# Branch sums moved to GpSimd, and three pieces of work moved in the order of a two-layer mixer kernel

## The diff under test

The sums of the second and third branch into MERGED2 go from VectorE to GpSimd: VectorE writes the gated product to one of four parts of X (two before), GpSimd adds it, and VectorE waits for that add before it reuses the part two branches later. ScalarE takes out the first gate unit of each step ahead of the exponentials of that step, not behind them. The subtraction for the second unit of the output projection moves from before the third branch's products to behind the fourth's last. For layer 1, the rounding of the first `c` unit moves one expert step earlier, the subtraction of the second moves from between two pieces of `normed_features` to the last expert step, and TensorE waits for that second unit only at the fifth tile.

```diff
@@ -418,6 +418,8 @@
         x_hi_ready = sem("x_hi_ready")
         x_split = sem("x_split")
         merged2_rounded = sem("merged2_rounded")
+        branch_gated = sem("branch_gated")
+        branch_added = sem("branch_added")
         merged2_split = sem("merged2_split")
         c_squares_ready = sem("c_squares_ready")
         c_rstd_ready = sem("c_rstd_ready")
@@ -893,6 +895,10 @@
         SCALE = dict(mla=MLA_DIM ** -0.5, sw=HD ** -0.5, df=32.0 ** -0.5)
         BRANCH = dict(mla=0, sb=1, sw=2, df=3)
 
+        def gate_part(i):
+
+            return X[:, 2 + i // 2, i % 2 * BANK:i % 2 * BANK + BANK].rearrange("p (a n) -> p a n", a=2)
+
         def probs_before(n):
 
             return sum(OUT_HEADS[kind] // 2 for kind, _ in SOFT[:n])
@@ -1373,9 +1379,8 @@
 
                 evac(OTS[1], J_SBX[0], cat(J_SBX[0], 2, T), ACT.Copy, scale=0.5)
                 exps(0)
+                gate(6)
                 for n in range(6):
-                    if n < 5:
-                        gate(6 + 2 * n)
                     if n:
                         half_outputs(n - 1)
                     if n < 5:
@@ -1385,6 +1390,8 @@
                     if n == 5:
                         rounds(L, DENSE_AT["out", 0])
                     turned_probs(n)
+                    if n < 4:
+                        gate(8 + 2 * n)
                     if n < 5:
                         exps(n + 1)
                 rounds(L, DENSE_AT["out", 1])
@@ -1429,8 +1436,8 @@
                 for n in range(N_HIDDEN + 1):
                     if n:
                         evac(HIDT[:, (n - 1) % 2, :], J_TURN[n - 1], PS[J_TURN[n - 1][0]][:, 0:T])
-                    if n == N_HIDDEN and L < LAYERS - 1:
-                        rounds(L + 1, 0, 1)
+                    if n >= N_HIDDEN - 1 and L < LAYERS - 1:
+                        rounds(L + 1, n - (N_HIDDEN - 1))
                     if n < N_HIDDEN:
                         ps = filled(se, at(L, J_UP[n]))
                         act(th[:, n % 2, 0:T], ps[:, 0:T], ACT.Tanh, scale=0.5).then_inc(moe_th_ready, 1)
@@ -1506,13 +1513,23 @@
                 po.tensor_scalar(row_rs[:, 0, :], row_rs[:, 0, :], 1.0, EPS, ALU.mult, ALU.add)
                 po.drain()
                 po.tensor_tensor(row_rs[:, 1, :], row_rs[:, 0, :], neghalf[:, 0:4], ALU.pow).then_inc(c_rstd_ready, 1)
+                def add_branch(n):
+                    for i in range(4):
+                        po.wait_ge(branch_gated, L * 8 + 4 * n + i + 1)
+                        m = MERGED2[:, 2 * i:2 * i + 2, :]
+                        po.tensor_tensor(m, m, gate_part(i), ALU.add).then_inc(branch_added, 1)
+
                 for b in range(2):
+                    if b:
+                        add_branch(0)
                     po.wait_ge(df_squares_ready, L * 2 + b + 1)
                     po.tensor_tensor(row_rs[:, 0, :], row_sum[:, b, :], inv_width[:, 4:8], ALU.mult)
                     po.drain()
                     po.tensor_scalar(row_rs[:, 0, :], row_rs[:, 0, :], 1.0, EPS, ALU.mult, ALU.add)
                     po.drain()
                     po.tensor_tensor(row_rs[:, 2 + b, :], row_rs[:, 0, :], neghalf[:, 0:4], ALU.pow).then_inc(df_rstd_ready, 1)
+                add_branch(1)
+
                 def ln_scale(i):
                     for t in range(2):
                         po.wait_ge(variance_ready, L * 4 + 2 * i + t + 1)
@@ -2224,13 +2241,17 @@
                         full_at(job)
                         m = MERGED2[:, 2 * i:2 * i + 2, :]
                         sg = SG[:, KD * j + 2 * i:KD * j + 2 * i + 2, :]
-                        part = X[:, 2, i % 2 * BANK:i % 2 * BANK + BANK].rearrange("p (a n) -> p a n", a=2)
-                        stt(m if j == 0 else part, sg, 1.0, cat(job, 2, T), ALU.add, ALU.mult).then_inc(*free(job))
-                        if j:
+                        part = gate_part(i)
+                        if j > 1:
+                            ve.wait_ge(branch_added, L * 8 + (j - 2) * 4 + i + 1)
+                        last = stt(m if j == 0 else part, sg, 1.0, cat(job, 2, T), ALU.add, ALU.mult)
+                        last.then_inc(*free(job))
+                        if j in (1, 2):
+                            ve.drain().then_inc(branch_gated, 1)
+                        if j == 3:
                             ve.drain()
                             last = tt(m, m, part, ALU.add)
-                            if j == 3:
-                                last.then_inc(merged2_ready, 1)
+                            last.then_inc(merged2_ready, 1)
 
                 def merged_rest(i):
                     ve.wait_ge(merged2_rounded, L * 4 + i + 1)
@@ -2251,10 +2272,11 @@
                         if n == 4:
                             gated(0)
                         weights(n + 1)
-                subtracts(L, DENSE_AT["out", 1])
                 gated(2)
                 for i in range(4):
                     gated(3, [i])
+                    if i == 3:
+                        subtracts(L, DENSE_AT["out", 1])
                     if i:
                         merged_rest(i - 1)
                 merged_rest(3)
@@ -2274,11 +2296,9 @@
                     ve.wait_ge(ln_rstd_ready, L * 4 + 2 * i + t + 1)
                     ts(X[:, t, :], X[:, t, :], ln_mean[:, t, 0:1], ln_rstd[:, t:t + 1], ALU.subtract, ALU.mult).then_inc(x_normed, 1)
 
-                def normed_features(J, before_last):
+                def normed_features(J):
 
                     for i in range(4):
-                        if i == 2:
-                            before_last()
                         ve.wait_ge(x_hi_ready, 4 + L * 4 + i + 1)
                         for a in range(2):
                             k = 2 * i + a
@@ -2467,7 +2487,7 @@
                         for k in range(0, KD, 2):
                             scaled(TOKENS[:, k, BANK:], J_GATHER2[k], k, N_SLOTS - BANK)
                     if n == N_HIDDEN and L < LAYERS - 1:
-                        subtracts(L + 1, 0)
+                        subtracts(L + 1, 0, 1)
                     for step in SCATTERS[n]:
                         add(*step)
                     if DOWN_DONE[n] is not None:
@@ -2491,7 +2511,7 @@
 
                 if L < LAYERS - 1:
                     normalise_tokens(1, 1)
-                    normed_features(J_XT3, lambda: subtracts(L + 1, 1))
+                    normed_features(J_XT3)
                 else:
                     ve.drain()
                     residual([0])
@@ -2928,8 +2948,10 @@
                         last.then_inc(slot_free[dense_unit(L, what, i) % 4], 1)
 
                 outs = [take(J_C[t])[:, 0:416] for t in range(2)]
-                halves = [split_unit("c", i, 4, 416) for i in range(2)]
+                halves = [split_unit("c", 0, 4, 416)]
                 for k, t in [(k, t) for t in range(2) for k in range(KD)] if L == 0 else [(k, t) for k in range(KD) for t in range(2)]:
+                    if k == 4 and len(halves) == 1:
+                        halves.append(split_unit("c", 1, 4, 416))
                     x_parts_ready(k, t)
                     own, (w_hi, w_lo) = slice(t * P, t * P + P), halves[k // 4]
                     last = three(outs[t], X_HI[:, k, own], HT_LO[:, k, own], w_hi[:, k % 4, :], w_lo[:, k % 4, :],
```

## The computation

```python
def token_mixers(x, ...):
    ...                       # o_a: 4 heads, o_b: 4 heads (stick breaking), o_c: 8 heads (window), o_d: 4 heads (differential)
    o_d = (rms_norm(o, subln) * (1.0 - lam_init)).reshape(b, s_len, D_WIDTH)
    gates = jax.nn.sigmoid(jnp.einsum('bsd,de->bse', x, w_gate) + b_gate).reshape(b, s_len, N_BRANCH, D_MODEL)
    merged = (gates[:, :, 0] * jnp.einsum('bsw,wd->bsd', o_a, w_br_a)
              + gates[:, :, 1] * jnp.einsum('bsw,wd->bsd', o_b, w_br_b)
              + gates[:, :, 2] * jnp.einsum('bsw,wd->bsd', o_c, w_br_c)
              + gates[:, :, 3] * jnp.einsum('bsw,wd->bsd', o_d, w_br_d))
    return jnp.einsum('bsd,de->bse', merged, w_out)

def second_block(x, ...):
    for l in range(2):
        mix = token_mixers(x, ...)
        x = layer_norm(DN_ALPHA * x + mix, ln1_g[l], ln1_b[l])
        ffn = grouped_moe(x, ...)
        x = layer_norm(DN_ALPHA * x + ffn, ln2_g[l], ln2_b[l])
    return x
```

## Where the time went without the edit

| | |
|---|---|
| median of 3 runs | 2369.18 us (2363.63 to 2369.47) |
| profiled execution: its time | 2366.44 us |
| profiled execution: span | 2364.4 us |
| TensorE matmul busy | 2198.2 us (93%) |
| VectorE busy | 977.2 us (41%) |
| ScalarE busy | 609.8 us (26%) |
| GpSimd busy | 39.9 us (2%) |
| granted TensorE clock, mean | 0.971 of full |

### Its profile

How to read it: one execution, slowest core, us unless ns; L and a number is a source line. 1 busy time by engine, 2 the same in 40 slices (tenths; PEclk the granted TensorE clock), 3 DMA queues, 4 the chain that set the end, 5 groups by cost and what they waited for, 6 DMA issues and landing times.

```text
span 2364.4 us, 26626 instructions
## 1 busy us (share of the span) xinstructions
PE 2198.2 (93%) x11048; PEld 1580.0 (67%) x11048; DVE 977.2 (41%) x1549; ACT 609.8 (26%) x985; POOL 39.9 (2%) x82
## 2 busy tenths in 40 slices
PE   6999999999997889999999899999799998899997
PEld 3677778756686769979988653334399887533343
DVE  3333333526433246565645631121466466311213
ACT  3111222312211134444544210010135432100110
POOL 0000000100000000000000000000000000000000
PEclk9999999999997899999999989999899999899999
DMA  9555331222230144535334167889344331678892
GB/s 369 222 224 222 144 134 68 108 74 97 81 109 34 40 157 179 189 119 180 133 108 160 49 267 313 338 326 389 137 167 157 108 143 66 263 303 339 327 386 106
DMA packets 53878, 433.46 MB, mean 183 GB/s; under 512 B 7168, under 2 KB 8448, under 8 KB 17536
## 3 DMA queue, kind: packets, MB, share of 16 engines
q1 hardware_dynamic: 49904, 423.35, 46.6%
q10 hardware_dynamic: 3856, 8.42, 1.0%
HBM read 430.71 MB, written 1.05 MB: 183 GB/s over the span
## 4 chain that ended last, share of the span: by engine, by line
PE 56%; issue 37%; DVE 2%; DVEq 1%; ACT 1%; DMA 1%; POOL 1%; POOLq 0%; SPq 0%; ACTq 0%
PE bank L2576 17%; PE bank L3237 10%; PE bank L2569 5%; PE bank L3239 5%; PE bank L3290 5%; PE bank L3292 3%; PE bank L2513 2%; PE bank L3305 1%; PE bank L3201 1%; PE bank L2720 1%; PE bank L2678 1%; DVEq L2230 1%; DMA ring<-in_early 1%; PE bank L3256 1%; PE bank L3269 1%
## 5 line engine op out<-in xcount | busy, mean ns | idle before, releaser
L2576 PE MATMUL bank<-X_HI,ring_lo 128*128 128x256 f32 x1472 | 267.6, 282 | 2.2 <-issue 2.2
L2576 PE MATMUL bank<-HT_HI,W_HI 128*128 128x512 f32 (+1 forms) x704 | 239.3, 340 | 8.4 <-DVE ring_lo L1645 4.1
L2576 PE MATMUL bank<-HT_HI,ring_lo 128*128 128x512 f32 (+1 forms) x704 | 240.1, 341 | 0.0
L2576 PE MATMUL bank<-HT_LO,W_HI 128*128 128x512 f32 (+1 forms) x704 | 238.1, 338 | 0.0
L2576 PEld LDWEIGHTS bank<-X_HI,ring_lo 128*128 128x128 f32 x1472 | 228.0, 188 | 3.6 <-issue 3.5
L2576 PE MATMUL bank<-HT_LO,ring_lo 128*128 128x256 f32 x736 | 207.1, 281 | 0.0
L1058 ACT ACTIVATE W_HI<-ring 128x2048 fp32r<-128x2048 f32 x66 | 126.5, 1917 | 292.8 <-PE bank L2576 228.7
L3237 PE MATMUL bank<-ring,TOKENS 128*128 128x512 f32 x416 | 190.3, 601 | 3.6 <-issue 3.6
L2462 DVE SCALAR_TENSOR_TENSOR tmp<-th,bank 128x256 f32<-128x256 f32 x50 | 21.1, 422 | 409.5 <-ACT th L1436 409.5
L1645 DVE TENSOR_TENSOR ring_lo<-ring,W_HI 128x2048 fp32r<-128x2048 f32 x66 | 151.1, 2289 | 51.4 <-ACT W_HI L1058 51.3
L2002 DVE TENSOR_TENSOR ring_lo<-ring,ring_lo 128x2048 fp32r<-128x2048 f32 (+2 forms) x64 | 142.1, 2230 | 49.6 <-ACT ring_lo L1252 48.3
(11 more groups left out here) (482 smaller groups left out, 3205.5 us busy)
## 6 DMA issues: line engine op xcount, KB each, us to landing
ring<-in_early SPq DMA_DIRECT2D x64, 2048.0 KB, 8.2
ring<-in_l_moe_in SPq DMA_DIRECT2D x38, 2048.0 KB, 12.7
ring<-in_l_dense SPq DMA_DIRECT2D x62, 1024.0 KB, 4.9
ring<-in_l_moe_out SPq DMA_DIRECT2D x12, 2048.0 KB, 12.1
slot<-in_l_moe_in SPq DMA_DIRECT2D x10, 2048.0 KB, 9.3
HT<-in_l_moe_in SPq DMA_DIRECT2D x8, 2048.0 KB, 10.9
slot_xg<-in_l_moe_in SPq DMA_DIRECT2D x8, 2048.0 KB, 10.7
ring<-in_l_moe_out SPq DMA_DIRECT2D x14, 1024.0 KB, 11.3
```

Of the source, the lines that this page charges most:

```text
L2576: last = mm(out, a, b, start=start and n == 0, stop=stop and n == 2)
```

## On the chip

Faster: a run takes 1.0% less time than it did.

The changed kernel takes 2343.98 us (median of 6 runs, 2341.08 to 2345.41) against 2369.07 us before; the ratio is 0.990 with a 95% interval of 0.9887 to 0.9913. The profiled execution has a span of 2341.3 us (2364.4 before).

A forecast was written before the change was run, and what follows sets the result against it. TensorE, busy 93% of the span, was taken to bound the kernel, so only its idle time could be won. Gains of 4.0, 4.2 and 3.5 us summed to 11.7 us, giving 2357.5 us, range 2350 to 2365 us.

The forecast's parts named there:

- Between the layers: Between the layers, TensorE starts once the first piece of features is split, 1708.2 against about 1712.4: 4.0 us, once.
- Softmax steps: In the softmax steps, the fourth step's 1.76 us gate-bank wait goes in each layer, the fifth's returns: 3.5 us.
- Merge: After the fourth branch, 4.2 us is won of TensorE's 4.5 us wait over two layers for MERGED2's first split piece.
- The reason put first for the merge: At the merge, VectorE loses eight adds of 0.69 us a layer, 5.5 us, so the first piece is split in time.
- The prediction's way to a slower kernel: GpSimd adds over 3 us delay the reciprocal root and merge 8 us a layer: about 2378 us; slower 0.04.

## Looking back

### Why the prediction was wrong in its size, and where its mechanism held

The main cause of the measured gain is that TensorE, which sets the time, no longer idles at three kinds of place: for a gate's bank in the softmax steps, for the first split piece of the merged branches, and for the second weight unit between the layers. Matched matmul by matmul, the stretches that the change touches took 215.2 us in one execution of the old kernel, 216.6 us in another, and 197.2 us in both profiled executions of the new one: 18.0 to 19.4 us of the 25 us between the medians. The prediction named these three places and summed 11.7 us, to 2357.5 us.

- **Between the layers: right.** It was predicted that TensorE would start once the first piece of features is split, 4.0 us sooner. The wait fell from 5.8 to 1.8 us and the stretch from 24.25 to 20.21 us.
- **Softmax steps: the step that failed first.** Of the 6.4 us that TensorE waited for a gate's bank over both layers, the prediction counted 3.5 us, one wait of 1.76 us in each layer. It put the layer's other wait in the fifth step, where it was to come back as a wait for VectorE's probabilities, and gave no row for that. The other wait was in the third step (1.48 us in layer 0), for the same reason as in the fourth: ScalarE took the second gate's bank only behind the exponentials, the first gate's tanh and a 1.91 us rounding. The reorder removed both. With it alone, these stretches took 40.21 and 33.83 us instead of 43.98 and 37.51 us: 7.4 us, twice the count, of which 6.4 us are the waits. In the fifth step TensorE's wait for the probabilities was 0.9 us over both layers, against 1.0 us before.
- **Merge: right place, sized too small.** The prediction counted 4.2 us, out of 4.5 us of waiting. With the sums and the moved subtraction alone, the merge and the projection behind it took 8.3 us less. In the complete change a slow stretch ahead of the merge takes 1.8 us of this back (54.11 us at a granted clock of 0.97 instead of 52.30 us at 1.00), and 6.5 us are left. What goes beyond the wait is busy time of TensorE, in layer 0 mostly by the clock: in the old kernel the 2.29 us wait was followed by 4.05 us at a granted clock of 0.60, and the same matmuls of the new one ran at 1.00. That the wait brings the slow clock is not shown. With only the work between the layers moved, the wait stayed and the merge of layer 0 ran at 1.00 (10.65 us instead of 11.78 us); with all moves kept and the adds put back on VectorE, the wait was all but gone and the projection behind the merge still took 34.09 us at 0.95.
- **The reason put first for the merge was not needed.** The prediction named the eight adds taken off VectorE first and the moved subtraction second. With all moves kept and the adds put back on VectorE, TensorE still waited only 0.5 us over both layers instead of 4.5 us: the 2.29 us subtraction had stood ahead of the third branch's products and was as long as the wait of layer 0. The touched stretches were 1.0 us shorter with the adds on GpSimd, less than the 1.4 us between two executions of the old kernel. No run moved the adds alone, so whether they would have been enough is open.
- **GpSimd was not held up enough to matter.** The prediction's way to a slower kernel was a GpSimd held up beside VectorE, with adds of over 3 us. They took 1.3 us each, and VectorE waited 1.60 us for the reciprocal root behind the first four, as it had before. This row of the changed kernel's groups of GpSimd (busy us, mean ns) shows all 16:

```profile
L1520 POOL TENSOR_TENSOR arena<-arena,X 128x512 f32<-128x512 f32 x16 | 20.2, 1296 | 39.0 <-DVEq L2250 39.0
```

- **The range left out the clock of untouched code.** With the touched stretches sized right, the forecast would have been 2350 to 2351 us, at the foot of its range of 2350 to 2365 us. Another 5 to 7 us of the measured difference lie where the kernels are equal. In the first profiled execution of each kernel the new one was 8.9 us ahead when the second block began, before the first changed instruction, and lost 3 us of it in the last layer's experts, at a granted clock of 0.94 instead of 1.00. The old program, run again, took 78.05 us for the first block's attention instead of 84.71 us, at a granted clock of 0.80 instead of 0.74, and lost as much in other stretches; its runs spread over 13 us, and the sum of all untouched stretches went from 2140.7 to 2153.5 us over eight profiled executions of the old, the new and the partly changed kernels. What stays open is why all 11 runs of the new kernel fell within 5.5 us, on the fast side. Chance is one reading; that the shorter second block changes the granted clock of later stretches is another, but the first block's attention runs ahead of every edit.

### What to carry to other kernels

Read every wait of the bounding engine at its own time before it is counted: two waits in one summed line need not be of the step one supposes, and what their removal gives can exceed them (7.4 us for 6.4 us of waits in the softmax steps). Before work goes to another engine, try moving what stands in its way: one subtraction moved behind the last product did what the eight adds were credited with. When a gain is within one per cent, compare traces by numbered matmuls, stretch by stretch, since the granted clock of untouched code can give or take as much as the change.

### What the runs showed of the hardware that had not been expected

- **The granted clock differs between executions of one program.** 301 matmuls took 84.71 us at 0.74 of full clock and 78.05 us at 0.80, on the same instructions. The clock has two levels, 1.2 and 2.4 GHz, and these are means over stretches with both. The Trainium skill, page "TensorE: Matmul & The Clock Gate", part on the HAM clock gate, says that the number of slow matmuls at a kernel's start is "run-variable". The traces here agree: at the start of the changed kernel the second 16 matmuls took 1.92 us in one execution and 3.64 us in another. They show a clock that differs in the middle of a program too. Of the slow start the Trainium skill says there that it costs under 1% of a typical span; no run here sizes it. The old kernel's 31 runs spread over 13 us, 0.6% of their time, which is half of what the change gained; how much of that spread is clock was not measured.
- **GpSimd and VectorE hold each other up.** A weight subtraction of VectorE that began while a GpSimd add ran took 2.86 us instead of 2.28 us, and the 128x4 multiply of GpSimd behind it took 2.25 us instead of 0.20 us. Timelines of the two engines in the changed kernel:

```profile
1290.66 2.86 DVE L2019 TENSOR_TENSOR ring_lo<-ring,ring_lo 128x2048 fp32r<-128x2048 f32 x1
```

```profile
1286.24 5.13 POOL L1520 TENSOR_TENSOR arena<-arena,X 128x512 f32<-128x512 f32 x4 [17.97 <-DVEq L2250]
1291.33 2.25 POOL L1526 TENSOR_TENSOR row_rs<-row_sum,inv_width 128x4 f32<-128x4 f32 x1
```

The Trainium skill, page "SBUF — State Buffer", section "SBUF: two separate sides", says that the two engines share a pair of ports under an exclusive lock, and that a VectorE operation with two SBUF inputs and a GpSimd operation that reads SBUF exclude each other for the whole instruction. The rows agree: the subtraction is longer by 0.58 us, the last add ran 0.7 us into it, and the multiply ends as the subtraction does, at 1293.5 us. It cost nothing here, since TensorE was busy with the branches' projections until 1299.8 us.
